# Absolute queries and mask copies in attention, run by ScalarE in place of VectorE

## The edit

The absolute value of the queries was a multiplication by -1 and a maximum on VectorE; it becomes the Abs function on ScalarE. The two copies of the transposed mask out of the PSUM bank become copies on ScalarE. Shapes, order in the program and buffers stay as they are.

```diff
-                pg.op('dve', lambda e: e.scalar_tensor_tensor(
-                    out=absq[:, 4 * half:4 * half + 4, :], in0=qh, scalar=-1.0, in1=qh, op0=ALU.mult, op1=ALU.max),
-                    reads=[B('qabsT_t', par, half)], writes=[B('absq', half)])
+                pg.op('act', lambda e: e.activation(out=absq[:, 4 * half:4 * half + 4, :], in_=qh, func=AF.Abs),
+                      reads=[B('qabsT_t', par, half)], writes=[B('absq', half)])
...
-                    pg.op('dve', lambda e: e.tensor_copy(out=mbT2[par][0:16, 16, :], in_=banks_bf[bk][0:16, 0:128]),
+                    pg.op('act', lambda e: e.copy(out=mbT2[par][0:16, 16, :], in_=banks_bf[bk][0:16, 0:128]),
...
-                    pg.op('dve', lambda e: e.tensor_copy(out=mbT2[par][:, i0:i0 + nn_, :], in_=srcv),
+                    pg.op('act', lambda e: e.copy(out=mbT2[par][:, i0:i0 + nn_, :], in_=srcv),
```

## The computation

```python
def block(args):
    qa, qi, qw, qc = args
    admissible = key_chunk[None, :] <= qc[:, None]
    rel = jax.nn.relu(jnp.einsum('bqhd,bsd->bqhs', qi, ik))
    score = jnp.einsum('bqhs,bqh->bqs', rel, qw)
    score = jnp.where(admissible[None], score, -jnp.inf)
    _, sel = lax.top_k(score, k_top)
    ...
    logits = jnp.einsum('bqhc,bqkc->bqhk', qa, c_sel).astype(jnp.float32) * ATTN_SCALE
    logits = jnp.where(valid[:, :, None, :], logits, -jnp.inf)
    p = jax.nn.softmax(logits, axis=-1).astype(c.dtype)
    o_lat = jnp.einsum('bqhk,bqkc->bqhc', p, c_sel)
    o = jnp.einsum('bqhc,chd->bqhd', o_lat, w_uv)
```

## Baseline

| | us |
|---|---|
| time before, median of 3 runs | 1430.08 (1427.72 to 1451.39) |
| the profiled execution | 1432.54 |
| its span (slowest core, core 7) | 1430.8 |
| busy in the span: TensorE (PE) | 1052.0 |
| VectorE (DVE) | 891.0 |
| ScalarE (ACT) | 740.6 |
| GpSimd (POOL) | 321.8 |
| count of the threshold search, line 1012, x240 | 342.1 |
| exponentials, line 1075, x304 | 209.5 |

### Its profile

How to read it: one execution, slowest core, us unless ns; L and a number is a source line. 1 busy time by engine, 2 the same in 40 slices (tenths; PEclk the granted TensorE clock), 3 DMA queues, 4 the chain that set the end, 5 groups by cost and what they waited for, 6 DMA issues and landing times.

```text
span 1430.8 us, 23023 instructions; the slowest of 8 cores (1389.3 to 1430.8 us)
## 1 busy us (share of the span) xinstructions
PE 1052.0 (74%) x6606; PEld 541.9 (38%) x6606; DVE 891.0 (62%) x1821; ACT 740.6 (52%) x1382; POOL 321.8 (22%) x318
## 2 busy tenths in 40 slices
PE   1996677778778889999857999989457677778100
PEld 1652233333323334444433444445244444445000
DVE  3656799999999999999821334446632222223495
ACT  4834566768767878888743222246313332323242
POOL 1046302221201212222221000012123333332122
PEclk9998578989999999999988999999769898899655
DMA  9502914547466667988576320046238788887695
GB/s 193 126 1 38 113 21 74 89 60 107 75 93 97 78 91 103 115 106 113 80 101 130 50 28 3 1 148 221 81 118 266 240 279 270 265 288 242 218 322 203
DMA packets 72197, 187.63 MB, mean 131 GB/s; under 512 B 16712, under 2 KB 28488, under 8 KB 65920
## 3 DMA queue, kind: packets, MB, share of 16 engines
q0 software_dynamic: 49184, 87.41, 36.6%
q1 hardware_dynamic: 18272, 86.05, 19.5%
q10 hardware_dynamic: 4608, 12.58, 2.2%
HBM read 223.07 MB, written 88.08 MB: 217 GB/s over the span
## 4 chain that ended last, share of the span: by engine, by line
PE 41%; DVE 22%; issue 12%; DMA 9%; ACT 7%; another core or an unknown queue 3%; POOL 3%; DVEq 0%; ACTq 0%; SPq 0%; POOLq 0%
DVE R L1012 12%; PE ps L1265 8%; PE ps L1660 5%; PE ps L1684 5%; DMA R<-y_rows 4%; DMA R<-w_in 3%; PE ps L627 2%; PE ps L1249 2%; PE ps L1257 2%; PE ps L1089 2%; PE ps L1071 2%; PE ps L874 2%; PE ps L1072 2%; PE ps L1090 2%
## 5 line engine op out<-in xcount | busy, mean ns | idle before, releaser
L1012 DVE TENSOR_SCALAR_CACHE_REDUCE R<-R 128x272 bf16<-128x272 f32 (+14 forms) x240 | 342.1, 1425 | 11.8 <-DVE R L1023 1.0
L1075 ACT ACTIVATE R<-ps,R 128x512 bf16<-128x512 f32 x304 | 209.5, 692 | 69.4 <-PE ps L1072 61.8
L864 ACT ACTIVATE R<-ps 128x400 bf16<-128x400 f32 (+14 forms) x352 | 159.7, 514 | 54.0 <-PE ps L859 47.6
L1089 PE MATMUL ps<-R 128*128 128x512 bf16 x304 | 119.0, 391 | 33.4 <-ACT R L1097 31.6
L1101 POOL TENSOR_TENSOR R<-R 128x512 bf16<-128x512 f32 x32 | 40.6, 1270 | 451.9 <-ACT R L1099 375.1
L1071 PE MATMUL ps<-R 128*128 128x512 bf16 x304 | 119.4, 393 | 7.7 <-DVE R L1018 3.8
L874 PE MATMUL ps<-R 128*128 128x400 bf16 (+14 forms) x352 | 104.5, 374 | 27.5 <-POOL R L847 18.1
L1072 PE MATMUL ps<-R 128*128 128x512 bf16 x304 | 119.0, 391 | 0.0
L1090 PE MATMUL ps<-R 128*128 128x512 bf16 x304 | 118.9, 391 | 0.0
L1265 PE MATMUL ps<-R 128*128 128x512 bf16 x512 | 116.4, 380 | 0.0
L1660 PE MATMUL ps<-R 128*128 128x192 bf16 x1024 | 94.4, 253 | 6.6 <-issue 6.6
(11 more groups left out here) (215 smaller groups left out, 1911.2 us busy)
## 6 DMA issues: line engine op xcount, KB each, us to landing
R<-expert_bf SPq DMA_DIRECT2D x32, 1024.0 KB
R<-x SPq DMA_DIRECT2D x32, 512.0 KB
expert_bf<-w_eg POOLq DMA_DIRECT2D x32, 512.0 KB
expert_bf<-w_eu POOLq DMA_DIRECT2D x32, 512.0 KB
expert_bf<-w_ed POOLq DMA_DIRECT2D x32, 512.0 KB
R<-expert_bf SPq DMA_DIRECT2D x32, 512.0 KB
R<-y_rows SPq DMA_DIRECT2D x16, 1024.0 KB
out<-R ACTq DMA_DIRECT2D x16, 512.0 KB, 11.5
```

The lines of the kernel that those rows point to most:

```text
L864: pg.op('act', lambda e, bx=bx, ri=ri: e.activation(out=rbuf[ri][:, 0:n], in_=banks[bx][:, 0:n], func=AF.Relu), reads=[PB[bx]], writes=[B( ...
L1012: pg.op('dve', lambda e: e.tensor_scalar(out=junkbf[:, 0:S], in0=sc[:, 0:S], scalar1=mids[:, n_ - 1:n_], scalar2=None, op0=ALU.is_ge, op1= ...
L1075: pg.op('act', lambda e: e.activation(out=pT[pi], in_=banks[bl][:, 0:512], func=AF.Exp, scale=ATTN_SCALE, bias=negsh[:, par:par + 1]), rea ...
L1089: e.matmul(banks[bO][:, 0:512], lhsT=ckeys[:, i, 0:128], rhs=pT[pi], start=first, stop=last_)
```

## Forecast, written ahead of the run

Attention was taken as bound by VectorE where the change acts. 23 us less in the first stretch, 2 us lost in the second and loads only moved made about 21 us less: 1409 us, likely between 1393 and 1430.

## Measured

Run time went down by 1.1%.

The kernel with the change takes 1413.22 us (median of 20 runs), the kernel before 1428.05 us (20 runs). The ratio is 0.9892, with a 95% interval of 0.9862 to 0.9921. That is about 15 us less: faster, by less than 2%. The forecast was 1409 us. In some executions the cores of one half of the chip run longer at a lower clock; the ratios leave these out, and in the one trace that has such a half only the other four cores are used.

The account below looks back on a forecast made before the run.

Parts of the forecast that it names:

- The first term: Attention, 190 to 545 us: VectorE loses some 22 us, stays busiest, and the stretch takes about 332 us, 23 us less.
- ScalarE's part: Moved pieces on ScalarE: some 40 us in all, about 24 in the first stretch and 16 in the second.
- The second term: Attention, 545 to 705 us: three engines nearly level, only 0 to 5 us can be gained; 2 us lost assumed.
- the warning that ScalarE might become the bottleneck: Attention: in-order ScalarE's copies delay Relus or exponentials, the added 40 us outweigh the relief, some 15 us lost, 1445 us.
- The tail: After 705 us: loads of w_in (5.61 us per block) and w_ba (15.99 us) set the end, moved earlier, not shortened.

## Review

### Why the prediction was right, and which term was off

Attention is cut here into a first stretch, from the close of the first half tile to the end of the eighth tile, a second one to the end of the thirteenth, and a tail. Lengths are means over the eight cores, with the copies alone over four.

**The main cause: VectorE's own time in the first stretch.** The change takes work from the engine that sets the pace there. VectorE's busy time fell by 19.0 us on core 7 (324.96 to 305.97), and the stretch fell from 340.6 to 323.1 us. Measured between equal places of VectorE's own program, from its 35th count to the end of the eighth tile, it fell from 334.1 to 319.9. With the change made and idle work of the same length put back on VectorE, for which nobody waits, that length was 334.3 us: the gain was gone, although ScalarE still did all the moved work. That also refutes the strongest rival account, that TensorE had been held up by mask banks waiting behind the long counts in VectorE's queue. Under it the gain would have stayed, and the copies alone would have brought nearly all of it; they brought about 2 us.

**The first term was too large.** The prediction took 22 us off VectorE between 190 and 545 us and made 23 us of time of them. 17.5 us came of it, and only 14.2 between equal places of VectorE's program, since in the kernel after two more of its counts lie ahead of the first cut. The pieces were counted rightly: on core 7 their lengths add up to 21.6 us between 190 and 545 us, and to 20.2 in the shorter stretch measured here. The mis-sized step is to take a piece's length for the time that it costs VectorE: in the profile a piece runs into the next one. In the kernel before, core 7, an absolute value that begins at 195.78 and takes 0.69 us overlaps the next piece by 0.09:

```profile
195.78 0.69 DVE L927 SCALAR_TENSOR_TENSOR R<-R 128x512 bf16<-128x512 bf16 x1
196.38 0.22 DVE L1018 SCALAR_TENSOR_TENSOR R<-R 128x1 f32<-128x1 f32 x2
```

With the moved work done by neither engine, VectorE's busy time in the first stretch fell by 15.1 us, where the lengths add up to 20.2; 1.4 us of the gap are small instructions that stood longer in that run. ScalarE's part was too large likewise: 24 us more were foreseen for the first stretch, and its busy time on core 7 rose by 14.2. A new wait took little: with less to do, VectorE reached the bound before TensorE had made it (3.1 us on core 7), but its time without work in the stretch rose only from 17.0 to 17.8 us. That the whole time came within 4 us of the forecast is partly luck: 21 us were forecast and 15 measured, and the forecast started from a median of three runs, 1430.08, where twenty gave 1428.05; from there it would have been 1407.

**The halves of the change don't show what each is worth.** From VectorE's 35th count to the end of the eighth tile, the absolute queries alone saved 4.8 us, the copies alone 1.7, both 14.2 (8.0, 2.2 and 17.5 in the first stretch as a whole). The main cause is a stall that the prediction did not know of: small VectorE instructions that meet one of GpSimd's products stand until it has ended, up to 2.6 us for a piece of 0.22. Four lines that the change leaves alone took 58.9 us there before, 1.8 more with the queries alone, 4.6 more with the copies alone and 0.2 less with both; with that taken out the parts are worth about 6.6, 6.3 and 14.0 us. With fourteen of GpSimd's builds left out, these pieces stand no longer than 1.4 us, the kernel before is 11.9 us shorter in the first stretch, and the copies alone are worth 8.4 us. The Trainium skill ("SBUF — State Buffer", section "Who interferes with whom") says that VectorE and GpSimd share one pair of ports that one instruction holds to its end. The traces agree on the small instructions: in the kernel before all 218 that stood 0.3 us or more beyond the usual end within 0.2 us of the end of a GpSimd product; the ports themselves no run shows. Nor does one show why the scaling that stood 2.6 us was the one to wait, though its record begins 0.65 us before the product's. By the same section a scaling that also writes out its accumulator, as the count does, does not contend; here too the trace agrees: in the kernel before 23 counts over 1,424 scores ran beside a GpSimd product and took 1.69 us, the same as the 105 others.

**The second term was right within 3 us, and so was its reason in the main.** The prediction expected 0 to 5 us from VectorE's relief between 545 and 705 us, with three engines nearly level, took them back because of ScalarE's added work, and set down a loss of 2 us. Measured was a gain of 0.6 us, with VectorE relieved of 11.6 us on core 7. With the moved work done by neither engine the stretch took 162.9 us, against 166.4 before and 165.8 with the change: relief by itself is worth 3.5 us there, and ScalarE's added work costs 2.9. TensorE is the fullest engine there: 154 us of matmuls in 166 us at a granted clock of 1.00, before and after. In the first stretch the added work cost nothing (from VectorE's 35th count 319.8 us with the work left out, 319.9 with the change). So the warning that ScalarE might become the bottleneck was true of one stretch, for 2.9 us, not for the 40 us that were moved onto it.

**The tail was right.** The loads behind attention were said to be moved only: the tail took 62.9 us before and 62.5 after.

The sum of the parts, -14.2 from VectorE's 35th count on, -0.6 and -0.4, is 15.2 us, and about 15 us were measured in the whole time. Where the stalls fall is not something that a count of moved pieces can foresee: from VectorE's 35th count on they fell by 0.2 us with the change, and with the copies alone they rose by 4.6.

### What to carry to other kernels

Cut a trace at the same work of the engine that sets the pace and compare the lengths stage by stage: here they told 2 us apart where whole times scatter by 20, and they showed that relief of one engine is worth its busy time only in the stages where that engine is the fullest. Do not add up the lengths of pieces for what an engine gains, since neighbours overlap: 20.2 us of pieces held VectorE for some 15 to 17. Before counting on relief, read the next engine's busy share in the same stage, since that is where the gain ends. And look through the pace-setting engine's small instructions for pieces much longer than the shortest of their shape: in this kernel leaving out a neighbour's work of 1.9 us per tile shortened the first stretch by 11.9 us, beside 14.2 to 17.5 for the change.

### What the runs showed of the hardware

VectorE's add of 128 x 128 numbers and its scaling of 128 x 18 stood until a GpSimd product ended, 2.4 and 2.6 us where their shortest are 0.29 and 0.22 us; with GpSimd's builds left out the first eight tiles were 11.9 us shorter, and which pieces are hit changes from kernel to kernel, by up to 5 us in these tiles. The profile shows this as busy time of VectorE, not as a wait. Abs on ScalarE, bf16 from SBUF to SBUF, took 0.63 us for 512 columns without a table load beyond those already there.
